# The eight steps of the first query and key projection, moved between the eight heads of the latent queries on TensorE

## What was changed

The eight steps of qk1 no longer stand behind the eight latent queries: step h now stands right behind head h. The wait for qk1's weights moves to just behind the first head. Banks, operands and the signals that each product gives are the same.

```diff
                     r = 64 * (h % 2)
                     mm(bank[4 + h % 4][:, 0:T - lo], wuk[r:r + 64, h // 2, :], qaT[r:r + 64, h // 2, lo:T],
                        start=True, stop=True).then_inc(lat_done, 1)
-
-                pe.wait_ge(w_in_in[QK], l * 16 + 16)
-                project_tokens("qk1")
+                    if h == 0:
+                        pe.wait_ge(w_in_in[QK], l * 16 + 16)
+                    project_tokens("qk1", h, h + 1)
 
                 jobs, jb = JOBS[l], JOB_BASE[l]
```

## What the kernel has to compute

```python
proj = x @ w_in
qa, ckv, qi, ki, wi, qr, kr, vr, gr = jnp.split(proj, SPLIT_POINTS, axis=-1)
qa = qa.reshape(b, t, A_HEADS, A_HEAD_DIM)              # 8 heads of 64
q_lat = jnp.einsum('bthd,hdc->bthc', qa, w_uk)          # latent queries, to 128 features
o_lat = indexed_sparse_attention(q_lat, ckv, qi..., ki, wi * (IDX_HEADS ** -0.5), n_sel)
...
qr = rotary(qr.reshape(b, t, R_HEADS, R_QK_DIM), pos)   # retention's queries and keys
kr = rotary(kr.reshape(b, t, R_HEADS, R_QK_DIM), pos) * (R_QK_DIM ** -0.5)
```

## Where the time went without the edit

| | before |
|---|---|
| median of the runs | 1483.01 us |
| the profiled execution: its own time | 1488.59 us |
| its span | 1486.7 us |
| TensorE busy | 1438.6 us (97%) |
| VectorE, ScalarE, GpSimd busy | 353.1, 254.7, 138.1 us |
| mean granted clock of TensorE | 0.986 |
| chain that ended last: TensorE's share | 95% |

### Its profile

How to read it: one execution, slowest core, us unless ns; L and a number is a source line. 1 busy time by engine, 2 the same in 40 slices (tenths; PEclk the granted TensorE clock), 3 DMA queues, 4 the chain that set the end, 5 groups by cost and what they waited for, 6 DMA issues and landing times.

```text
span 1486.7 us, 21279 instructions
## 1 busy us (share of the span) xinstructions
PE 1438.6 (97%) x8428; PEld 743.3 (50%) x8428; DVE 353.1 (24%) x1093; ACT 254.7 (17%) x608; POOL 138.1 (9%) x169
## 2 busy tenths in 40 slices
PE   8999998999999999999989999999999999999996
PEld 4755444544454445445437554444454454554552
DVE  0443561111111111111143424511111111111112
ACT  1244111111111111111122441011111111111110
POOL 2031111000000000000000212100000000000000
PEclk9999999999999999999999999999999999999998
DMA  9722428999999999999945224299999999999990
GB/s 333 283 108 86 170 79 329 410 404 406 393 398 399 407 392 403 406 404 392 347 163 198 83 110 175 78 364 414 406 409 417 412 413 408 409 416 416 415 397 35
DMA packets 103489, 471.66 MB, mean 317 GB/s; under 512 B 11744, under 2 KB 18080, under 8 KB 70544
## 3 DMA queue, kind: packets, MB, share of 16 engines
q1 hardware_dynamic: 91344, 442.32, 74.8%
q0 software_dynamic: 12096, 28.70, 5.5%
HBM read 484.91 MB, written 3.35 MB: 328 GB/s over the span
## 4 chain that ended last, share of the span: by engine, by line
PE 95%; DVE 3%; issue 1%; DMA 1%; ACT 1%; SPq 0%; DVEq 0%; POOL 0%; POOLq 0%; ACTq 0%
PE bank L607 30%; PE bank L645 16%; PE bank L569 15%; PE bank L686 6%; PE bank L579 5%; PE bank L697 5%; PE bank L912 4%; PE bank L630 2%; PE bank L953 2%; PE bank L807 1%; PE bank L565 1%; PE bank L788 1%; PE bank L545 1%; PE bank L938 1%; PE bank L689 1%
## 5 line engine op out<-in xcount | busy, mean ns | idle before, releaser
L607 PE MATMUL bank<-ring,region 128*64 128x256 f32 x4096 | 455.9, 381 | 1.7 <-issue 1.7
L607 PEld LDWEIGHTS bank<-ring,region 128*64 128x64 f32 x4096 | 296.8, 138 | 176.2 <-issue 39.6
L569 PE MATMUL bank<-region 128*128 128x512 f32 x512 | 267.5, 607 | 1.4 <-ACT region L1120 1.4
L645 PE MATMUL bank<-ring,region 128*64 128x512 f32 x1024 | 249.3, 608 | 2.4 <-ACT region L1120 1.4
L1506 DVE TENSOR_TENSOR region<-region,bank 128x256 f32<-128x256 f32 x64 | 27.0, 421 | 559.8 <-ACT region L1113 559.8
L1120 ACT ACTIVATE region<-bank 128x512 f32<-128x512 f32 x128 | 76.4, 597 | 474.3 <-PE bank L645 474.3
L1795 POOL DMA_INDIRECT region<-h_rows,rank_i x64 | 63.6, 994 | 919.1 <-DVE region L1485 847.7
L645 PEld LDWEIGHTS bank<-ring,region 128*64 128x64 f32 x1024 | 62.3, 136 | 162.6 <-issue 86.6
L569 PEld LDWEIGHTS bank<-region 128*128 128x128 f32 x512 | 78.0, 191 | 58.1 <-issue 54.9
L579 PEld LDWEIGHTS bank<-const,region 128*128 128x128 f32 x512 | 66.9, 195 | 69.2 <-ACT region L1104 42.8
L1113 ACT ACTIVATE region<-bank 128x256 f32<-128x256 f32 x64 | 24.6, 385 | 413.7 <-PE bank L607 413.7
(11 more groups left out here) (206 smaller groups left out, 855.7 us busy)
## 6 DMA issues: line engine op xcount, KB each, us to landing
ring<-in_w_gate_dram SPq DMA_DIRECT2D x64, 2048.0 KB, 10.4
ring<-in_w_up_dram SPq DMA_DIRECT2D x64, 2048.0 KB, 12.7
ring<-in_w_down_dram SPq DMA_DIRECT2D x64, 2048.0 KB, 9.0
ring<-in_w_in_dram SPq DMA_DIRECT2D x8, 2048.0 KB, 17.4
ring<-in_w_o_dram SPq DMA_DIRECT2D x4, 2048.0 KB, 11.0
ring<-in_w_in_dram SPq DMA_DIRECT2D x4, 1024.0 KB, 8.4
ln_par<-in_ln_g_dram POOLq DMA_DIRECT2D x4, 512.0 KB, 5.8
ln_par<-in_ln_b_dram POOLq DMA_DIRECT2D x4, 512.0 KB, 7.3
```

What stands on the lines that cost most here:

```text
L569: last = mm(bank[SUM_BANKS[n][half]][0:w, :], selg[:, u, t0:t0 + w], y_sb[:, u, half * 512:(half + 1) * 512], start=False, stop=stop, skip ...
L607: last = mm(bank[5][64 * e:64 * e + 64, part * F:(part + 1) * F], xgT[:, u, kk, 64 * e:64 * e + 64], w[:, e, kk, :], start=(kk == 0), stop ...
L645: last = mm(bank[6][64 * e:64 * e + 64, :], mo["h2"][:, j * 128 + 64 * e:j * 128 + 64 * e + 64], w[:, e, j, half * 512:(half + 1) * 512], ...
```

## On the chip

Run time went up by 1.4%.

| | before | after |
|---|---|---|
| median of the runs, us | 1482.92 (4 runs, 1482.65 to 1485.64) | 1501.85 (4 runs, 1500.98 to 1514.18) |
| ratio after/before, of the means | | 1.0143, 95% interval 1.0089 to 1.0196 |
| the profiled execution, us (span) | 1488.59 (1486.7) | 1501.99 (1500.2) |
| mean granted clock | 0.986 | 0.982 |

The kernel became slower, by 18.9 us in the medians and by 13.5 us between the spans of the two profiled executions. The two differences are not the same because the profiled execution of before was itself 5.7 us above its median: in it the clock fell once in each layer.

A forecast was written before the change was run, and what follows sets the result against it. TensorE was taken as the bound: 4.3 us over full-clock length in two layers, less 0.4 us for the meta queries' copy and some 0.4 for a shortened dip, gave 1483.0 - 3.5 = 1479.5 us, range 1477.9 to 1482.6.

The forecast's parts named there:

- dense steps put in after the first head mostly keep the clock up: Mixed stretch of latent queries and qk1: interleaved steps hold TensorE's clock; some 0.4 us taken off for a shortened dip.
- The index scores from which the prediction reasoned: First index scores, sparse but followed at once by dense projections: full clock though TensorE was busy only 1.37 of 2 us.
- it only mixes the two: Latent queries and qk1 steps: same instructions in another order, so what the change can remove is lost time.
- The sum of 10.5 and 10.3 us: Latent queries plus qk1 at full clock: 10.5 us against 13.4 in the first layer, 10.3 against 11.7 in the second.
- the half-clock dip that I wanted to remove: TensorE at half speed from the latent queries until well inside qk1; nearly all of 4.3 us over both layers.
- The 11.7 us: Second layer before the change: latent queries and qk1 together, 4.10 and 7.60 us, set against 10.3 at full clock.
- nearly all of the 4.3 us: Both layers' latent queries and qk1: time above full-clock length, put down to the clock except 0.2 us of relu pacing each.
- The way to the other side: Mixed stretch: half-wide heads keep TensorE at half speed, some 6 us more per layer, about 1495 us; chance of slower 0.06.
- The dense attention stage behind makes that improbable: Attention after the mixed stretch: its density was the reason to doubt half speed lasting through the stretch, about 1495 us.
- The 0.4 us taken off for the copy of the meta queries: After the mixed stretch: the copy, no longer hidden by the long qk1, was to cost 0.4 us of the gain.

## Looking back

### Why the prediction was wrong

Forecast: 1479.5 us, 3.5 faster. Measured: 1501.85 us, 18.9 slower. The main cause: in the one-to-one alternation of 64-row products (the latent heads) and 128-row products (the steps of the projection) TensorE's clock, once it has fallen, stays at half to the end of the stretch. In the second layer that was 27 us at half clock (827.1 to 854.4), and the stretch took 24.6 us where the same 16 products took 10.55 us when the heads were given 128 rows. The smaller cause is the switch itself, 0.2 us each time at full clock, 15 times in a layer.

- "I take from this that dense steps put in after the first head mostly keep the clock up." This is the step of the prediction that failed with the largest loss. In the second layer the steps did not keep the clock up, nor bring it back. With the change in the second layer alone, seven of ten executions took about 1500 us, the others 1486 to 1489. Groups of two and of four heads and steps had falls of the clock as well, but those in their traces ended within the stretch, and none of their 30 executions took over 1490 us. The index scores from which the prediction reasoned were followed by dense 128-row products without a switch among them, so they said nothing on this pattern.
- "The change adds no instruction and removes none; it only mixes the two." This is true of the instructions, but mixing has a price, which the prediction put at nothing. A product of 64 rows beside one of 128 takes 0.20 us more at full clock (0.65 for 0.46 us, 1.06 for 0.86). At half clock it takes about 0.29 us more (1.15 and 2.00 us, against twice the full-clock lengths of 0.43 and 0.86). The order before has one such switch in this place, the new one 15. A price of this kind was to be read in the trace of before. Later in the first layer eight instructions of the projection take 3.43 us behind 128-row logits (L788) but 3.63 us behind a 16-row product (L807):

```profile
89.39 3.43 PE bank L686 x8
...
94.18 0.41 PE bank L807 x2
94.59 3.63 PE bank L686 x8
```

  The Trainium skill, on the page "TensorEngine Tiling (Array Packing)", section Tiling Modes, says that changing the tiling mode drains TensorE; this case's traces agree, with 0.20 us for each change between 64 and 128 rows.
- The sum of 10.5 and 10.3 us for the two stretches at full clock. It is about right for products that don't switch: 10.8 and 10.55 us with 128-row heads in the new order. With the switches it was 13.7 us in the first layer and 13.5 us in the second (in an execution that kept its clock). That ate up the whole gain of the first layer, 13.7 for 13.4 us, although the half-clock dip that I wanted to remove was absent there. (The 11.7 us from which the second layer's gain was taken counts an overlap of 0.07 us twice; it was 11.6.)
- The gain by the clock, "nearly all of the 4.3 us", was taken as the difference from that sum, with each head at its share of the columns. But in the order before the heads stand together, and heads on different halves of the rows run beside each other: four in a row take 1.12 us with a switch, not 1.84. The trace of before shows 6.8 and 3.4 us at half clock in the two stretches, so the clock cost 3.4 and 1.7 us. At full clock the old order would take less than the prediction's sum, an estimated 10.0 and 9.9 us (13.4 and 11.6 less these). One head at a time gives the overlap up, which the prediction did not count.
- The way to the other side, "the half-wide heads between the steps keep TensorE at half speed to the end of the mixed stretch", is what happened, in one layer of the profiled execution, and the chance given to it was far too small. Its price was too low as well: 6 us a layer, where the second layer lost 13.0 us in the stretch and 1.4 us behind it. Doubling the prediction's own 10.3 us would have given 9 us over the 11.6 of before, and the switches were missing from it. The half-wide heads were needed for it: with 128-row heads in the same order the clock stayed full in both stretches of the trace, and none of ten executions took over 1485.23 us. But they are not enough: with nearly as large a share of time on 64 rows and 7 switches, the clock came back.
- "The dense attention stage behind makes that improbable": the clock did come back there, but only some 3.5 us after the stretch, which is most of the 1.4 us above.
- The 0.4 us taken off for the copy of the meta queries was more than any trace shows. With 128-row heads in the new order the first layer had 0.05 us of wait and 1.38 us for logits that take 1.14 us in the order of before; in the change itself the logits took 1.23 us.
- How it adds up, against the estimate of 10.0 and 9.9 us for the order before at full clock: 14 more switches in each of two layers are 5.6 us. The two stretches with switches at full clock take 13.7 + 13.5 - 19.9 = 7.3 us more, and the rest of that, some 1.7 us, is put down to the lost overlap. Half clock adds 24.6 - 13.5 = 11.1 us in the second layer's stretch and 1.4 us behind it. That makes 19.8 us. The medians are 18.9 us apart, but the executions behind the median of before have no trace that would tell how long the clock was down in them; the quickest execution of before in any comparison, 1481.35 us, is 20.5 us under the median after. Between the two profiled executions the second stretch and what follows it account for 14.4 us and the first for 0.3 us; 1.2 us come back elsewhere, which was not followed up.

What stays open: why the clock doesn't come back at 15 switches but does at 7. Fewer switches also mean longer unbroken runs of 128-row products, and no run here tells these two apart. Nor is it shown why the clock fell in the second layer and not in the first in the profiled execution. One execution of the change took 1514.18 us, with a mean clock of 0.973. It would fit both layers at half clock, but it has no trace here.

### What to carry to other kernels

Before products are interleaved on TensorE, compare their shapes: the rows of the weights first. Products of 64 and of 128 rows belong in blocks, or the small ones can be padded with zeros to 128 rows, which took away 0.2 us per switch here: 10.55 us for the mixed stretch at full clock, not 13.5. Padding isn't free where the small products stand together, since it gives up the overlap of the two halves (0.46 us for each padded head, 1.12 us for four 64-row heads with a switch). In the order of before, padding changed the time by less than the noise (1484.46 against 1485.28 us). A product that shows as 100% busy can still hold such a wait, so compare the length of one and the same instruction in different neighbourhoods, and judge an order by many executions when the clock falls in some of them only.

### What was not expected of the hardware

- Zeros can be cheaper than fewer rows: the mixed order with padded 128-row heads took 1482.23 us, with 64-row heads 1501.85 us.
- Heads on rows 0 to 63 and on rows 64 to 127 run beside each other when they follow directly: 0.66 us for two of 272 columns, 1.11 us for two on the same half, both with a switch in front. The Trainium skill says so on the page "TensorE: Matmul & The Clock Gate", Part 3 (Packing small matmuls — row/col tiling): small products on different groups of rows run concurrently. The traces agree. One head at a time gives this up.
- Half clock without idleness: TensorE was counted as busy 10.00 of 10 us from 835 to 845 and was granted 0.50 all the while.
- One program has quite different times on one chip: the second-layer kernel 1485.96 to 1502.38 us, the kernel before 1481.35 to 1488.9 us, and the mean granted clock falls as the time rises.
